# Products of the low token parts last within each piece of expert weights, with waits of their own

## The edit

The three products of a piece's half were issued together. Now the four high-token products of a piece (two halves, by high and by low weights) come first and the two low-token products last. Where the token part is new (the first `up_like` of a pass, the first piece of each `down`, and the third of the last `down`), the wait for the low part stands behind the high-token products, and a wait for the high part of the same half stands ahead of them. The wait for both halves of `xg_lo` ahead of a pass is gone.

```diff
@@ -1322,14 +1322,16 @@
                               start=(tt == 0), stop=(tt == TT - 1))
                 last.then_inc(slots_ready, 1)
 
-            def stream(bank, q, turns, piece, k, tok_hi, tok_lo, first, last_one):
-
-                o = ps[0:CAP, bank, :]
-                wh = w_hi[:, q % RING, piece * 512:piece * 512 + 512]
-                wl = w_lo[:, q % RING, piece * 512:piece * 512 + 512]
-                mm(o, tok_hi, wh, start=first, stop=False)
-                mm(o, tok_hi, wl, start=False, stop=False)
-                return mm(o, tok_lo, wh, start=False, stop=last_one)
+            def by_high(bank, q, piece, tok_hi, first):
+
+                at_ = slice(piece * 512, piece * 512 + 512)
+                mm(ps[0:CAP, bank, :], tok_hi, w_hi[:, q % RING, at_], start=first, stop=False)
+                mm(ps[0:CAP, bank, :], tok_hi, w_lo[:, q % RING, at_], start=False, stop=False)
+
+            def by_low(bank, q, piece, tok_lo, last_one):
+
+                at_ = slice(piece * 512, piece * 512 + 512)
+                return mm(ps[0:CAP, bank, :], tok_lo, w_hi[:, q % RING, at_], start=False, stop=last_one)
 
             pe.wait_ge(pick_done, 1)
             gather()
@@ -1346,14 +1348,19 @@
                 def of_block(xg, c):
                     return xg[:, c, :]
 
-                def up_like(bank):
+                def up_like(bank, fresh=False):
                     nonlocal r
                     for i in range(4):
                         q = Q_MOE + r
+                        if fresh and i % 2 == 0:
+                            pe.wait_ge(xg_hi_done, 2 * t + 1 + i // 2)
                         use(q, turns)
                         for k in range(2):
-                            c = 2 * i + k
-                            last = stream(bank, q, turns, k, k, of_block(xg_hi, c), of_block(xg_lo, c), c == 0, c == KD - 1)
+                            by_high(bank, q, k, of_block(xg_hi, 2 * i + k), i == 0 and k == 0)
+                        if fresh and i % 2 == 0:
+                            pe.wait_ge(xg_lo_done, 2 * t + 1 + i // 2)
+                        for k in range(2):
+                            last = by_low(bank, q, k, of_block(xg_lo, 2 * i + k), i == 3 and k == 1)
                         last.then_inc(sub_done, 1)
                         r += 1
 
@@ -1372,23 +1379,25 @@
                 def down(s):
                     nonlocal r
                     for k in range(4):
-                        if k == 0 or (s == STEPS - 1 and k == 2):
-                            pe.wait_ge(mT_lo_done, TURNED * t + s + 1 + k // 2)
+                        fresh = k == 0 or (s == STEPS - 1 and k == 2)
+                        if fresh:
+                            pe.wait_ge(mT_hi_done, TURNED * t + s + 1 + k // 2)
                         q = Q_MOE + r
                         use(q, turns)
                         for h in range(2):
-                            last = stream(4 + h, q, turns, h, k, mT_hi[:, k, :], mT_lo[:, k, :], s == 0 and k == 0,
-                                          s == STEPS - 1 and k == 3)
+                            by_high(4 + h, q, h, mT_hi[:, k, :], s == 0 and k == 0)
+                        if fresh:
+                            pe.wait_ge(mT_lo_done, TURNED * t + s + 1 + k // 2)
+                        for h in range(2):
+                            last = by_low(4 + h, q, h, mT_lo[:, k, :], s == STEPS - 1 and k == 3)
                         last.then_inc(sub_done, 1)
                         r += 1
 
                 for s in range(STEPS):
-                    if s == 0:
-                        pe.wait_ge(xg_lo_done, TT * t + TT)
                     if s == 1:
                         pe.wait_ge(racc_done, 2 * TT)
                     pe.wait_ge(silu_done, 1 + STEPS * t + s)
-                    up_like(0)
+                    up_like(0, fresh=s == 0)
                     if s >= 1:
                         turn_hidden(s - 1)
                     pe.wait_ge(mul_done, 1 + STEPS * t + s)
```

## The program it belongs to

```python
def swiglu(h, w_gate, w_up, w_down):          # w_gate, w_up (1024, 3584), w_down (3584, 1024)
    a = jnp.einsum('btd,df->btf', h, w_gate)
    u = jnp.einsum('btd,df->btf', h, w_up)
    return jnp.einsum('btf,fd->btd', jax.nn.silu(a) * u, w_down)

for e in range(N_EXPERTS):
    out = out + gates[..., e:e + 1] * swiglu(h, w_gate[e], w_up[e], w_down[e])
```

## The kernel as it stood

| | before |
|---|---|
| time, median of 3 runs | 1355.76 us (1352.11 to 1355.87) |
| the profiled execution's own time | 1351.73 us |
| its span | 1349.8 us |
| TensorE (PE) busy | 1337.4 us, 99% |
| its weight loads (PEld) busy | 995.0 us, 74% |
| VectorE (DVE) busy | 1090.6 us, 81% |
| ScalarE (ACT) busy | 920.3 us, 68% |
| the chain that ended last | PE 97%, DVE 2% |
| HBM traffic over the span | 315 GB/s |

### Its profile

The page is one execution under the profiler, slowest core; times in us unless marked ns, Lnnn a source line. Parts: engine busy times, 40 slices in busy tenths (PEclk is TensorE's granted clock), DMA queues, the critical chain, the costliest instruction groups (busy, mean ns, idle before and its releaser), DMA issues.

```text
span 1349.8 us, 21914 instructions
## 1 busy us (share of the span) xinstructions
PE 1337.4 (99%) x7435; PEld 995.0 (74%) x7435; DVE 1090.6 (81%) x1182; ACT 920.3 (68%) x1080; POOL 164.2 (12%) x127
## 2 busy tenths in 40 slices
PE   9999999999999999999999999999999999999997
PEld 8999999999976666666666666666666666666664
DVE  6766665487678889888888988888898889879887
ACT  7544454343377778777777877777787777768776
POOL 4000000010022001202200220220022013002200
PEclk9999999999999999999999999999999999999999
DMA  9655564645489999999999999999999999999990
GB/s 310 210 177 181 186 216 159 219 156 188 157 318 383 395 386 362 372 378 381 366 374 379 368 373 376 375 371 375 371 376 372 367 374 376 378 361 379 371 382 35
DMA packets 207671, 426.36 MB, mean 316 GB/s; under 512 B 7876, under 2 KB 54020, under 8 KB 207636
## 3 DMA queue, kind: packets, MB, share of 16 engines
q1 hardware_dynamic: 205124, 417.23, 85.0%
q0 software_dynamic: 2224, 7.87, 2.1%
q10 hardware_dynamic: 288, 0.79, 0.2%
HBM read 419.56 MB, written 6.29 MB: 315 GB/s over the span
## 4 chain that ended last, share of the span: by engine, by line
PE 97%; DVE 2%; ACT 0%; DMA 0%; issue 0%; SPq 0%; DVEq 0%; ACTq 0%
PE ps L1330 23%; PE ps L1331 23%; PE ps L1332 23%; PE ps L1089 8%; PE ps L1091 8%; PE ps L1090 8%; PE ps L1366 1%; PE ps L1151 1%; DMA tok<-x 0%; DVE w_lo L798 0%; DVE n_lo L805 0%; PE ps L1136 0%; PE ps L1304 0%; PE ps L1241 0%; PE ps L1231 0%
## 5 line engine op out<-in xcount | busy, mean ns | idle before, releaser
L798 DVE TENSOR_TENSOR w_lo<-raw,w_hi 128x1024 fp32r<-128x1024 f32 x792 | 917.9, 1216 | 64.0 <-ACT w_hi L586 63.7
L586 ACT ACTIVATE w_hi<-raw 128x1024 fp32r<-128x1024 f32 x792 | 796.1, 1056 | 123.8 <-PE ps L1332 84.6
L1330 PE MATMUL ps<-w_hi,xg_hi 128*80 128x512 f32 x896 | 354.6, 396 | 0.5 <-DVE xg_lo L1013 0.5
L1331 PE MATMUL ps<-w_lo,xg_hi 128*80 128x512 f32 x896 | 353.2, 394 | 0.0
L1332 PE MATMUL ps<-w_hi,xg_lo 128*80 128x512 f32 x896 | 352.2, 393 | 0.0
L1332 PEld LDWEIGHTS ps<-w_hi,xg_lo 128*80 128x80 f32 x896 | 132.4, 148 | 74.5
L1330 PEld LDWEIGHTS ps<-w_hi,xg_hi 128*80 128x80 f32 x896 | 132.6, 148 | 71.3 <-issue 0.6
L1331 PEld LDWEIGHTS ps<-w_lo,xg_hi 128*80 128x80 f32 x896 | 132.9, 148 | 70.2
L1089 PE MATMUL ps<-n_hi,w_hi 128*128 128x258 f32 x640 | 182.7, 285 | 0.1
L1090 PE MATMUL ps<-n_lo,w_hi 128*128 128x258 f32 x640 | 181.5, 284 | 0.0
L1091 PE MATMUL ps<-n_hi,w_lo 128*128 128x258 f32 x640 | 181.2, 283 | 0.0
(11 more groups left out here) (200 smaller groups left out, 1030.5 us busy)
## 6 DMA issues: line engine op xcount, KB each, us to landing
raw<-moe_w_gate SPq DMA_DIRECT2D x112, 1024.0 KB, 7.0
raw<-moe_w_up SPq DMA_DIRECT2D x112, 1024.0 KB, 7.6
raw<-moe_w_down SPq DMA_DIRECT2D x112, 1024.0 KB, 7.7
raw<-dense_w_gate SPq DMA_DIRECT2D x14, 1024.0 KB, 5.0
raw<-dense_w_up SPq DMA_DIRECT2D x14, 1024.0 KB, 5.2
raw<-dense_w_down SPq DMA_DIRECT2D x14, 1024.0 KB, 5.0
raw<-conv_w_in SPq DMA_DIRECT2D x12, 1024.0 KB, 5.2
raw<-conv_w_out SPq DMA_DIRECT2D x4, 1024.0 KB, 4.9
```

The costliest lines, as they stand in the source:

```text
L586: nc.scalar.activation(w_hi[:, q % RING, :], raw_sub(q), ACT.Copy).then_inc(hi_done, 1)
L798: nc.vector.tensor_tensor(w_lo[:, q % RING, :], raw_sub(q), w_hi[:, q % RING, :].bitcast(F32), ALU.subtract).then_inc(lo_done, 1)
L1330: mm(o, tok_hi, wh, start=first, stop=False)
L1331: mm(o, tok_hi, wl, start=False, stop=False)
```

## Measured

Change in run time: -0.38%.

The changed kernel took 1345.44 us (median of 7 runs, 1345.29 to 1351.74), the kernel before beside it 1352.11 us (7 runs, 1349.86 to 1355.87): ratio 0.9962, 95% interval 0.9947 to 0.9978, faster by 0.2 to 0.5%.

The account below looks back on a forecast made before the run. TensorE, busy 99% of the span, was taken to bound the expert stage. Stalls of 2.3 + 0.6 = 2.9 us, all on the path, were to go, giving 1352.9 us, 8 times in 10 between 1348.9 and 1355.6.

Parts of the forecast that it names:

- the time that it started from: Whole kernel before the change: median of three runs, 1355.76 us, from which the 2.9 us gain was taken.
- the pace of the products: Expert stage: a 128x512 product starts 0.23 us after the one before, whichever operand it has; no gain from these steps.
- TensorE sets the end: Expert stage: TensorE is busy 99% of the span, and the chain that ended last is 97% TensorE.
- only idle time ahead of low parts: Expert stage: only time TensorE stands still for a low part can go; nine weight-load waits, 2.9 us in all.
- the first pass: Start of the first pass: the load's 0.62 us idle, waiting for both halves of xg_lo, goes; counted as 0.6 us.
- The ends of the passes: Ends of the eight passes: nearly all of the load's 0.29 us idle goes, eight times, 2.3 us.
- all of the 2.9 us: Expert stage: the pass ends' 2.3 us and the first pass's 0.6 us, claimed to be all on the path.
- The feared cost of more waits: TensorE's queue: 11 more waits a pass; 88 exposed loads of 0.15 us add 13.2 us, about 1366 us; slower 0.05.

Follow-up runs that it names:

- the seven kernels: Kernel before, changed kernel, new order with old waits, old order with new waits, pass-end wait put back, mixed order, sorted order; group medians 1345.43 to 1350.22 us.

## Review

### Why the prediction was wrong

The main cause of the measured outcome is the stall of TensorE on low token parts, at the end of each pass and once at the start of the first. With the waits moved and the old order of products kept, the kernel took 1346.77 us against 1349.97: 3.2 us of the gain of 4.5 us. With only the wait at the pass's end put back into the changed kernel, it lost 2.05 us. The rest of the gain is the order of the products: with the new order and all the old waits the kernel took 1348.27 us, 1.7 us less than before. The prediction failed in two steps, the time that it started from and the pace of the products.

- That TensorE sets the end and that only idle time ahead of low parts was to be had from the waits: right. The first product of the last down stage came 369 ns after the last turn's start, now 28 ns; the first pass starts 0.68 us sooner.
- The ends of the passes were put at 8 x 0.29 = 2.3 us, the idle time of the weight load. The gaps themselves shrank by 8 x 0.34 = 2.7 us, counted from the start of the last turn to that of the first product. The term was too small by 0.4 us, and by luck the next point makes up for it.
- That all of the 2.9 us lay on the path: not quite. Behind the last pass TensorE now waits 1.41 us for VectorE's low part of the expert's output, 1.05 us before: the last stall became a wait 0.36 us longer.
- The first step that failed: that a product starts 0.23 us after the one before it whichever operand it has, so that "nothing of the 0.23 us steps goes away". The pace was put at nothing, and the new order alone gave 1.7 us by it. Its gate and up products start 230.7 instead of 231.2 ns apart; times read to 0.01 us do not show 0.5 ns, and there are 4032 expert products. Orders that change between high and low tokens twice a piece gave 230.5 to 230.7 ns, those that change four times 231.2 to 231.3, however far apart the two reads of the same weights lie. This sorts the orders that were run, but in the kernel before single steps across a change are no longer than others (231.2 against 231.3 ns), so the mechanism stays open, and so does the pace of the down products (231.2 to 231.9 ns), which doesn't follow this rule.
- The feared cost of more waits, up to 88 weight loads exposed: none is seen. Of two kernels with the old order, the one with the waits split starts its gate and up products 231.25 ns apart, the other 231.22, and the step behind the first product after a turn is no longer either (273 against 276 ns).
- The second step that failed, and the one that cost the forecast most: the starting point. 1352.9 us is the median of three runs, 1355.76, less 2.9. At a mean granted clock of 0.998 the kernel before took 1350.0 us, at 0.993 about 1355.7 us; the clock of the three runs is not known, but two of them, 1355.76 and 1355.87 us, are as long as the latter. So of the 7.4 us between the forecast (1352.86) and the changed kernel (1345.43), 5.8 us are a wrong starting point and 1.6 us a gain put too small. The spread of the three runs had been seen and was not read as two levels.

### What to carry to other kernels

A busy engine at 99% can still stand still at fixed places: read the few waits of its operand loads, with their counts, and match each to the part of the operand that it truly needs; a wait may be split by part, so that the products of the finished part cover the making of the other. Freeing the last such stall of a loop gained nothing here, as VectorE behind the loop's end had its own queue of work to finish. And where thousands of equal products bound the time, compare orders by the mean of their starts: about half a nanosecond each was worth 1.7 us here.

### What was not expected of the hardware

- The pace of products of 512 columns went with the order of their operands: 230.5 to 230.7 ns in gate and up with two changes between the high and the low token tiles a piece, 231.2 to 231.3 ns with four; by what mechanism is open. Work of ScalarE and VectorE beside them is not seen to slow them: in the kernel before, products during which both were busy throughout started 231.2 ns apart, those with both idle 232.4 ns.
- In the seven kernels expert products of 512 columns started 230.5 to 231.9 ns apart on average, at a granted clock of 1.00 (the 2.4 GHz level). The Trainium skill, "TensorE: Matmul & The Clock Gate", section "Wait — 56ns, not 53.3ns?", has 215.7 ns from start to start for 512 columns; the products here, with fp32r operands and a weight load each, take some 15 to 16 ns more, and the measurement decides.
- A weight load of 0.15 us starts about as early as the product before its own: in the changed kernel the load at 1206.67 us belongs to the product at 1206.90, and the product before that started at 1206.63. The Trainium skill, "TensorE: Matmul & The Clock Gate", section "Step-by-step: what each phase is for", says that loads are pulled ahead of running products; this trace agrees, with 0.23 us between load and product.
- The granted clock can fall near the start although TensorE is as busy as in an execution where it doesn't: 0.79 from 12 to 20 us in the profiled execution of before, after 3.22 us busy of the 4 us ahead, and 1.00 in that of the changed kernel, after 3.15 us busy of the same 4 us.
